# A two-layer decoder step on one core: the slot table of the experts made by narrow products and their token rows stored plainly, and the first quarters of h made on three engines

## The chip, the cores and the metric

The kernel runs on one core of one Trainium2 chip. Its engines are TensorE (PE, with PEld for its weight loads), VectorE (DVE), ScalarE (ACT), GpSimd (POOL) and SyncE (SP), which here only issues DMAs. The metric is the device time of one execution in microseconds (us); lower is better.

## The reference, cut to what matters

One inference step over 256 prompt tokens and 64 sample tokens (8 sequences of 8), so T = 320 token columns, through two layers of width 1024. All arrays are float32.

```python
for l in range(DEPTH):                                  # 2 layers
    sh1, sc1, gt1, sh2, sc2, gt2 = split(silu(c) @ w_ada[l] + b_ada[l], 6)
    h = x * (1 + sc1) + sh1                             # one scale and shift per sequence
    y = token_mixer(h, ...)                             # w_in (12 chunks of 256 columns), gMLP and HGRN2, w_out
    x = layer_norm(ALPHA * x + gt1 * y)
    h = x * (1 + sc2) + sh2
    if l == 0: f = swiglu(h, w_ff_gate, w_ff_up, w_ff_down)
    else:      f = moe_swiglu(h, ...)                   # below
    x = layer_norm(ALPHA * x + gt2 * f)

def moe_swiglu(h, w_router, e_gate, e_up, e_down):
    probs = softmax(h @ w_router)                       # 8 experts
    top_v, top_i = top_k(probs, 2);  top_v /= sum(top_v)
    combine = sum(one_hot(top_i) * top_v)               # [token, expert], two entries a token
    return sum(combine[:, e] * swiglu(h, e_gate[e], e_up[e], e_down[e]) for e in range(8))
```

## The kernel before

**Arithmetic.** Every large product is made of three products of rounded halves: `high x high + high x low + low x high`, where ACT writes the high half (`w_hi`, `act_hi`, a copy to the type fp32r) and DVE the low half (`w_lo`, `act_lo`, the difference). Weights come in chunks of 1 MiB: SP loads one into a slot of `raw_ring`, ACT and DVE split it into one of three slots of `w_hi` and `w_lo`, PE multiplies. SP loads a chunk only when the slot that it overwrites has been split, so it waits on `lo_ready`, the count of DVE's splits. For the chunks of `w_ada` (products of the conditioning vectors, not split) it waits on `ada_used`.

**The start.** PE multiplies eight chunks of `w_ada`, turns the token rows of x, and DVE makes the scale and shift of layer 0 from that (`modulation`, signal `mod_read`). Then `modulated` (ACT) and `modulate` (DVE) make h, in four quarters of two 128-row pieces: ACT the prompt columns, DVE the sample columns (signals `hp_ready`, `hs_ready`), ACT the high half (`h_hi`), DVE the low half (`h_lo`). In `win_first` PE starts on the first chunk of w_in when its low half (`make_lo(0)`) and the first quarter's low half are there, and takes the three products of each piece in turn. Two chunks of `w_ada` follow, then the second chunk of w_in. SP's list `order` says in which order chunks are loaded: after the first eight ada chunks and w 0, 1 come ada 8, w 2, ada 9, w 3, ada 10, 11. `w_rt`, the router's weights, are loaded ahead of all but the first four chunks, as rows of 8 floats.

**The experts.** The two sequences of steps around the change are the router (after layer 1's second norm) and the loop over the 8 experts, `experts`. Each expert works on up to 128 token slots. DVE writes `G[token, expert, slot]`, 0 or 1, by comparing each token's place (`posm`) with a row of numbers (`mark_slots`). Experts 0 and 1 get their tokens by products with G (`fill` with p = 0, from `tok_hi` and `tok_lo`, the halves of h by token rows). The later ones by an indirect DMA of POOL: h is kept in DRAM by token row (`h_rows`), `slot_token` holds the token number of each slot, and one DMA for each expert gathers 128 rows into `xrow`, which PE turns (`fill` with p > 0) and ACT and DVE split into `xg_hi` and `xg_lo`. For this POOL stores h twice after the router: the high halves plainly, and when those have landed the low halves with an adding DMA; six indirect DMAs then write 320 x 2 token numbers of 4 bytes to their places in the DRAM table `slot_tokens` (places worked out by DVE in `slot_places`), and one DMA reads the table back with its two indices exchanged.

At the end of each expert its output rows `y_hi`, `y_lo` (weighted by `wslot`) go back to the token columns by products with `GT[slot, token]` (`scatter`). GT is made once for each expert: PE multiplies G with `spread`, an identity of 128 columns beside 16 columns of combine weights (`token_map`: for each of three token tiles one product of 144, 144 and 80 columns), ACT copies 320 columns of it to GT, DVE adds up the weight columns to `wslot[:, e]`. Token map, the turned rows of later experts and the scatter share PSUM bank 0.

PE takes an expert's five full blocks of 512 columns and one of 256 in an order written out by hand in `experts`: gate, up, and one block later down. `used` in the lists of ACT and DVE splits the chunk three ahead at each use. The chunks numbered 0 to 6 are loaded ahead, before the loop starts; chunk 7 waits for the split of chunk 1.

Of the kernel before, what the change touches and what calls it, by code (L numbers as in the profile page):

```python
# [5 lines left out]
ALU = mybir.AluOpType  # L6
ACT = mybir.ActivationFunctionType
# [19 lines left out]
def hybrid_trunk(nc, x_prompt, x_sample, state_hgrn, c_prompt, c_sample, w_ada, b_ada, w_in, w_out,  # L27
# [31 lines left out]
    MAX_ROUNDS = NT  # L59
# [63 lines left out]
    order = [("ada", i) for i in range(8)] + [("w", 0), ("w", 1), ("ada", 8)]  # L123
    order += [("w", 2), ("ada", 9), ("w", 3), ("ada", 10), ("ada", 11)]
# [51 lines left out]
    with ExitStack() as ctx:  # L176
# [32 lines left out]
        slot_token = sb("slot_token", [P, MAX_ROUNDS, NE], I32)  # L209
        no_token = sb("no_token", [P, NE], I32)  # L210
        token_id = sb("token_id", [P, NT], I32)
        h_rows = nc.dram_tensor("h_rows", [T, D], F32, kind="Internal").ap()
        slot_tokens = nc.dram_tensor("slot_tokens", [MAX_ROUNDS * NE * P, 1], I32, kind="Internal").ap()
# [45 lines left out]
        with ExitStack() as c2:  # L259
# [27 lines left out]
            spread = sb("spread", [P, NT, P + 2 * NE], F32R, c=c2)  # L287
# [4 lines left out]
            place = sb("place", [P, 2, NT], I32, c=c2)  # L292
# [14 lines left out]
        with ExitStack() as c5:  # L307
            xg0 = [sb("xg0_hi", [P, KD, 2 * P], F32R, c=c5), sb("xg0_lo", [P, KD, 2 * P], F32R, c=c5)]
            aT_hi = sb("aT_hi", [P, 4, P], F32R, c=c5)
            aT_lo = sb("aT_lo", [P, 4, P], F32R, c=c5)  # L310
            GT = sb("GT", [P, T], F32R, c=c5)
        xg_hi, xg_lo = ([a[i] for a in (xg0, xg1)] for i in range(2))
# [102 lines left out]
        rt_row = signal("rt_row")  # L415
        spread_ready = signal("spread_ready", 2)
        rt_sub = signal("rt_sub")
        rt_exp = signal("rt_exp")
        router_dve = signal("router_dve")
        CHOSEN, PLACED = range(2)  # L420
# [22 lines left out]
        GT_mm = signal("GT_mm", NE)  # L443
        GT_read = signal("GT_read", NE)
        wsl_ready = signal("wsl_ready", NE)
# [88 lines left out]
        def _(sp):  # L534
# [76 lines left out]
        def _(pool):  # L611
# [7 lines left out]

            link(pool.memset(ident[:], 0.0))  # L620
# [6 lines left out]
            for i, h in enumerate(LEVELS):  # L627
# [27 lines left out]
            link(pool.iota(token_id[:], pattern=[[P, NT]], base=0, channel_multiplier=1))  # L655
            link(pool.memset(no_token[:], 0))
            link(pool.memset(slot_token[:], 0))
            pool.dma_start(slot_tokens.rearrange("(p c) n -> p (c n)", p=P),
                           slot_token[:].rearrange("p r e -> p (r e)")).then_inc(token_io.sem, 16)
            pool.memset(eps[:, 1:2], RMS_EPS).then_inc(consts.sem, 1)  # L660
            for l in range(DEPTH):

                if l == 0:
                    pool.wait_ge(hs_ready.sem, 1)
# [42 lines left out]
            pool.wait_ge(hp_ready.sem, hp_ready.at(DEPTH - 1, 7))  # L707
            for kk in range(KD):
# [3 lines left out]
            pool.wait_ge(h2_hi.sem, 2 * NT)  # L712
            pool.dma_start(h_rows[0:TP].rearrange("(t p) d -> p t d", p=P), tok_hi[:, 0:2, :].bitcast(F32)).then_inc(token_io.sem, 16)
            pool.dma_start(h_rows[TP:T], tok_hi[0:TS, 2, :].bitcast(F32)).then_inc(token_io.sem, 16)
            pool.wait_ge(token_io.sem, 16 * 3)
            pool.wait_ge(h2_lo.sem, 2 * NT)
            pool.dma_start(h_rows[0:TP].rearrange("(t p) d -> p t d", p=P), tok_lo[:].bitcast(F32),
                           accum_op=ALU.add).then_inc(token_io.sem, 16)
            pool.dma_start(h_rows[TP:T], tok_hi[TS:P, 2, :].bitcast(F32), accum_op=ALU.add).then_inc(token_io.sem, 16)
            pool.wait_ge(router_dve.sem, router_dve.at(0, PLACED))  # L720
            for j in range(2):
                for t, _, n in VTILES:
# [1981 lines left out]
```

## Time and profile before

| what | value |
|---|---|
| median of 3 runs | 1501.45 us (1497.73 to 1501.67) |
| the profiled execution | 1502.26 us, of which the span of the engines is 1500.5 us |
| PE busy | 1442.0 us, 96% |
| DVE, ACT, POOL busy | 1167.2, 908.1, 73.7 us |
| mean granted clock of PE | 0.984 |
| moved by DMA | 425.16 MB, mean 283 GB/s |
| first product of w_in | 40.04 us |
| router, about | 660 to 689 us |
| loop over the experts | 689.50 us to about 1482 us |

The times of rows count from the start of the span. The clock is given as a share of full speed: 1.00 is 2.4 GHz, 0.50 is 1.2 GHz. The idle time of an engine before a row stands in square brackets with what ended it.

### The profile page before, as it was taken

The page shows a single profiled execution, that of the slowest core. Times are in us where ns is not written, and L with a number is a line of the kernel's source. Part 1 is how long each engine was busy: PE and PEld are TensorE (multiplying, and loading weights), DVE is VectorE, ACT ScalarE, POOL GpSimd, SP SyncE. Part 2 cuts the span into 40 slices and gives each one's busy share as a digit, 9 for nine tenths or more (in the row PEclk, how much of TensorE's full clock was granted, in tenths as well). Part 3 has the DMA queues.
Part 4 walks back from the last instruction along what each step waited for, and adds up shares of the span by engine and source line. Part 5 has one row for each costly group of instructions (what it writes and reads, how often), then busy time and mean ns, then how long its engine had stood idle before and what let it go on. Part 6 is the DMA issues. An engine that isn't in the chain of part 4 may idle for free.

```text
span 1500.5 us, 24670 instructions
## 1 busy us (share of the span) xinstructions
PE 1442.0 (96%) x9688; PEld 1261.6 (84%) x9688; DVE 1167.2 (78%) x1254; ACT 908.1 (61%) x867; POOL 73.7 (5%) x107
## 2 busy tenths in 40 slices
PE   5999999999999999998899999999999999999995
PEld 4899889999998999867688888888888888888884
DVE  1556886665668667858789889898898898988988
ACT  1646455333334665645677777776767767777774
POOL 3000000000000100013100000000000000000000
PEclk9999999999999999998999999999999999999998
DMA  9994296634544634568999999999999999999997
GB/s 332 354 331 152 85 340 228 228 135 169 166 143 170 204 128 156 172 225 151 333 381 363 352 377 348 360 369 344 372 351 352 381 344 364 359 345 365 353 377 275
DMA packets 221191, 425.16 MB, mean 283 GB/s; under 512 B 8399, under 2 KB 80265, under 8 KB 221078
## 3 DMA queue, kind: packets, MB, share of 16 engines
q1 hardware_dynamic: 215670, 405.46, 77.2%
q0 software_dynamic: 5408, 18.13, 3.9%
q8 instruction: 79, 1.29, 0.4%
q14 instruction: 34, 0.28, 0.0%
HBM read 414.10 MB, written 9.45 MB: 282 GB/s over the span
## 4 chain that ended last, share of the span: by engine, by line
PE 74%; DVE 8%; DMA 4%; ACT 3%; issue 2%; DVEq 0%; ACTq 0%
PE bank L831 14%; PE bank L833 14%; PE bank L832 14%; PE bank L834 7%; PE bank L835 7%; PE bank L836 7%; DVE w_lo L1957 2%; DMA raw_ring<-in_e_up_dram 2%; DMA raw_ring<-in_e_down_dram 1%; PE bank L980 1%; PE bank L1399 1%; ACT w_hi L1643 1%; PE bank L853 1%; ACT w_hi L1555 1%; DVE w_lo L1948 1%
## 5 line engine op out<-in xcount | busy, mean ns | idle before, releaser
L1957 DVE TENSOR_TENSOR w_lo<-raw_ring,w_hi 128x2048 fp32r<-128x2048 f32 x261 | 597.4, 2290 | 86.3 <-ACT w_hi L1643 85.0
L1643 ACT ACTIVATE w_hi<-raw_ring 128x2048 fp32r<-128x2048 f32 x262 | 502.9, 1920 | 222.8 <-PE bank L833 185.1
L831 PE MATMUL bank<-w_hi,xg_hi 128*128 128x512 f32 (+1 forms) x768 | 293.0, 381 | 3.9 <-DVE xg_lo L2495 2.7
L833 PE MATMUL bank<-w_hi,xg_lo 128*128 128x512 f32 (+1 forms) x768 | 287.7, 375 | 0.0
L832 PE MATMUL bank<-w_lo,xg_hi 128*128 128x512 f32 (+1 forms) x768 | 287.1, 374 | 0.0
L834 PE MATMUL bank<-act_hi,w_hi 128*128 128x320 f32 x720 | 227.8, 316 | 6.5 <-DVE act_lo L2012 6.0
L835 PE MATMUL bank<-act_lo,w_hi 128*128 128x320 f32 x720 | 223.6, 311 | 0.0
L836 PE MATMUL bank<-act_hi,w_lo 128*128 128x320 f32 x720 | 223.6, 310 | 0.0
L1948 DVE TENSOR_TENSOR w_lo<-raw_ring,w_hi 128x2048 fp32r<-128x2048 f32 x65 | 148.5, 2287 | 66.0 <-ACT w_hi L1555 65.9
L831 PEld LDWEIGHTS bank<-w_hi,xg_hi 128*128 128x128 f32 x768 | 144.6, 188 | 29.0 <-DVE xg_lo L2495 3.3
L833 PEld LDWEIGHTS bank<-w_hi,xg_lo 128*128 128x128 f32 x768 | 144.4, 188 | 27.7
L832 PEld LDWEIGHTS bank<-w_lo,xg_hi 128*128 128x128 f32 x768 | 144.8, 188 | 23.6
L1555 ACT ACTIVATE w_hi<-raw_ring 128x2048 fp32r<-128x2048 f32 x65 | 123.9, 1906 | 55.4 <-PE bank L836 54.3
L834 PEld LDWEIGHTS bank<-act_hi,w_hi 128*128 128x128 f32 x720 | 136.3, 189 | 16.2 <-issue 7.1
L831 PE MATMUL bank<-w_hi,aT_hi 128*128 128x512 f32 x352 | 139.7, 397 | 5.1 <-DVE w_lo L1957 5.0
L833 PE MATMUL bank<-w_hi,aT_lo 128*128 128x512 f32 x352 | 138.4, 393 | 0.0
L832 PE MATMUL bank<-w_lo,aT_hi 128*128 128x512 f32 x352 | 138.2, 393 | 0.0
L835 PEld LDWEIGHTS bank<-act_lo,w_hi 128*128 128x128 f32 x720 | 136.4, 189 | 0.2
L836 PEld LDWEIGHTS bank<-act_hi,w_lo 128*128 128x128 f32 x720 | 136.2, 189 | 0.0
L831 PEld LDWEIGHTS bank<-w_hi,aT_hi 128*128 128x128 f32 x352 | 66.6, 189 | 19.9 <-DVE w_lo L1957 5.9
L833 PEld LDWEIGHTS bank<-w_hi,aT_lo 128*128 128x128 f32 x352 | 66.6, 189 | 14.6
L832 PEld LDWEIGHTS bank<-w_lo,aT_hi 128*128 128x128 f32 x352 | 66.7, 189 | 13.3
(406 smaller groups left out, 1866.3 us busy)
## 6 DMA issues: line engine op xcount, KB each, us to landing
raw_ring<-in_e_up_dram SPq DMA_DIRECT2D x89, 1024.0 KB, 5.3
raw_ring<-in_e_gate_dram SPq DMA_DIRECT2D x88, 1024.0 KB, 5.6
raw_ring<-in_e_down_dram SPq DMA_DIRECT2D x88, 1024.0 KB, 5.5
raw_ring<-in_w_ada_dram SPq DMA_DIRECT2D x24, 1024.0 KB, 8.2
raw_ring<-in_w_in_dram SPq DMA_DIRECT2D x24, 1024.0 KB, 7.0
raw_ring<-in_w_ff_gate_dram SPq DMA_DIRECT2D x11, 1024.0 KB, 5.3
raw_ring<-in_w_ff_up_dram SPq DMA_DIRECT2D x11, 1024.0 KB, 5.2
raw_ring<-in_w_ff_down_dram SPq DMA_DIRECT2D x11, 1024.0 KB, 4.8
```

The source lines that it names most:

```text
L831: pe.matmul(out, xh, wh, start=start, stop=False)
L832: pe.matmul(out, xh, wl, start=False, stop=False)
L833: return pe.matmul(out, xl, wh, start=False, stop=stop)
L834: pe.matmul(out, wh, xh, start=start, stop=False)
L835: pe.matmul(out, wh, xl, start=False, stop=False)
L836: return pe.matmul(out, wl, xh, start=False, stop=stop)
L853: last = pe.matmul(b[32 * g:32 * g + 32, 0:P], cT[:, KD // 2 * half + kk, :], w[:, kk, g * P:(g + 1) * P], start=(half == 0 and kk == 0), ...
L980: last = pe.matmul(score_rows(i, t)[:, h, :], Z[:, h, t0:t0 + n], Z[:, h, t0:t0 + n], start=True, stop=True)
L1555: act.activation(w_hi[:, i % SPL, :], slot, ACT.Copy).then_inc(hi_ready.sem, 1)
L1643: act.activation(w_hi[:, (NSPLIT + i) % SPL, :], moe_raw(i % NR), ACT.Copy).then_inc(hi_ready.sem, 1)
L1948: dve.tensor_tensor(w_lo[:, i % SPL, :], raw_slot(landed["w", i][0]), w_hi[:, i % SPL, :].bitcast(F32), ALU.subtract).then_inc(lo_ready.se ...
L1957: dve.tensor_tensor(w_lo[:, r, :], moe_raw(i % NR), w_hi[:, r, :].bitcast(F32), ALU.subtract).then_inc(lo_ready.sem, 1)
```

## The change

At the start, POOL makes the prompt and sample columns of the third and fourth quarter of h, ACT the prompt columns of the second, DVE those of the first and its high half too; the samples of the first two quarters stay with DVE. PE multiplies the high halves of w_in chunk 0 with both halves of h first, then one ada chunk, then the low halves of the chunk, so that `make_lo(0)` comes after the low halves of h on DVE. Before them PE makes 16 products of ones into bank 4 (`keep_busy`). `order` loads ada 8, 9, 10 ahead of w 2, and `w_rt` is loaded ahead of w 12.

At the router, POOL adds the halves of the prompt rows (DVE copies those of the samples) and stores the sums with plain DMAs; the adding DMAs, the six indirect ones, the table in DRAM and `slot_places` are gone. The token numbers come from `slot_map`: G multiplied with `slot_cols`, 18 columns (the token number twice, 8 weights, 8 low halves of weights), for all experts at once, in expert 0. GT is made on DVE by comparing `token_iota` with a slot's token number. Rows for expert e + 1 are turned in expert e, from expert 1 on.

```diff
-    order = [("ada", i) for i in range(8)] + [("w", 0), ("w", 1), ("ada", 8)]
-    order += [("w", 2), ("ada", 9), ("w", 3), ("ada", 10), ("ada", 11)]
+    order = [("ada", i) for i in range(8)] + [("w", 0), ("w", 1)] + [("ada", i) for i in (8, 9, 10)]
+    order += [("w", 2), ("ada", 11), ("w", 3)]
...
+            pe.wait_ge(vec_ready.sem, 1)
+            pe.wait_ge(consts.sem, 2)
+            keep_busy(bank[4], 16)
...
-            sp.dma_start(w_rt[:], tiled(w_router[0])).then_inc(rows_in.sem, 16)
             for n in range(4, len(loads)):
+                if loads[n][0] == ("w", NWIN):
+                    sp.wait_ge(rows_in.sem, 16 * NROWS)
+                    sp.dma_start(w_rt[:], tiled(w_router[0])).then_inc(rows_in.sem, 16)
                 load(*loads[n])
...
+            def first_quarters():
+
+                sh, sc = 0, KD
+                pool.wait_ge(mod_read.sem, mod_read.at(0, 0))
+                for kk in range(4, KD):
+                    link(pool.tensor_scalar(hmix[:, kk, 0:TP], xT[:, kk, 0:TP], modT[:, sc + kk, 0:1],
+                                            modT[:, sh + kk, 0:1], ALU.mult, ALU.add))
+                h_, x_ = (b[:, 4:KD, TP:T].rearrange("p k (b s) -> p k b s", s=DS) for b in (hmix, xT))
...
+                link(pool.tensor_tensor(h_, x_, scale, ALU.mult))
+                pool.wait_ge(hs_ready.sem, hs_ready.at(0, 1))
+                pool.wait_ge(hp_ready.sem, hp_ready.at(0, 1))
+                for a in (2, 3):
+                    ks = slice(2 * (a - 2), 2 * (a - 1))
+                    pool.sem_inc(hp_ready.sem, 1)
+                    pool.tensor_tensor(h_[:, ks], h_[:, ks], shift[:, ks], ALU.add).then_inc(hs_ready.sem, 1)
...
+            for i, (half, t) in enumerate(H2):
+                cols = slice(512 * half, 512 * half + 512)
+                if t < 2:
+                    dst = h_prompt[:, t, cols]
+                    pool.wait_ge(h2_lo.sem, i + 1)
+                    link(pool.tensor_tensor(dst, tok_hi[:, t, cols].bitcast(F32), tok_lo[:, t, cols].bitcast(F32), ALU.add))
+                else:
+                    dst = h_sample[TS * half:TS * half + TS, :]
+                    pool.wait_ge(h_copied.sem, half + 1)
...
+                    pool.dma_start(h_rows[P * t:P * t + P, cols], dst).then_inc(token_io.sem, 16)
...
+            pool.iota(token_iota[:], pattern=[[1, T]], base=0, channel_multiplier=0,
+                      allow_small_or_imprecise_dtypes=True).then_inc(consts.sem, 1)
...
-            act.activation(spread[:, 0:2, 0:P], ident[:].unsqueeze(1).to_broadcast([P, 2, P]), ACT.Copy)
+            act.wait_ge(consts.sem, 4 + DEPTH)
+            act.activation(slot_cols[:, :, 0:2], token_id[:].unsqueeze(2).to_broadcast([P, NT, 2]), ACT.Copy).then_inc(cols_ready.sem, 1)
...
+            def slot_map(rd):
+
+                pe.wait_ge(cols_ready.sem, 2)
+                pe.wait_ge(G_ready.sem, G_ready.at(rd, 1))
+                for e in range(NE):
+                    for t, t0, n in VTILES:
+                        last = pe.matmul(bank[0][:, MW * e:MW * (e + 1)], G[0:n, t, e, :], slot_cols[0:n, t, :],
+                                         start=(t == 0), stop=(t == NT - 1))
+                last.then_inc(map_mm.sem, 1)
...
-                    more = e < NE - 2
+                    more = 0 < e < NE - 1
...
+            def slot_rows(rd, e):
+
+                if e:
+                    dve.wait_ge(sc_mm.sem, sc_mm.at(rd, KD * e - 1))
+                dve.tensor_scalar(GT[:], token_iota[:], slot_id[:, e:e + 1], None, ALU.is_equal).then_inc(GT_ready.sem, 1)
```

PE's program around the first product of w_in, before (the last ada chunk of the start, two turns of its result, then the three products of the first piece):

```order
L853 MATMUL bank<-skdsp,cT 32x128 [waits raw_in5]
L853 MATMUL bank<-skdsp,cT 32x128 x15
L866 MATMUL bank<-ident,wide 128x36 [waits ada_row] x2
L834 MATMUL bank<-act_hi,w_hi 128x320 [waits lo_ready,h_lo]
L835 MATMUL bank<-act_lo,w_hi 128x320
L836 MATMUL bank<-act_hi,w_lo 128x320
```

The same place now, up to the first pair of products, and, after the dots, the end of chunk 0 (32 such products in all stand between):

```order
L875 MATMUL bank<-ident,wide 128x36 [waits ada_row] x2
L1062 MATMUL bank<-ones 128x128 [waits consts,vec_ready]
L1062 MATMUL bank<-ones 128x128 x15
L925 MATMUL bank<-act_hi,w_hi 128x320 [waits hi_ready,h_lo]
L926 MATMUL bank<-act_lo,w_hi 128x320
...
L862 MATMUL bank<-raw_ring,cT 32x128 [waits ada_row,raw_in2]
L862 MATMUL bank<-raw_ring,cT 32x128 x15
L931 MATMUL bank<-act_hi,w_lo 128x320 [waits lo_ready]
L931 MATMUL bank<-act_hi,w_lo 128x320 x15
```

The wait for the low half of the weights has moved from the first product to the last 16, and 16 products of ones stand ahead.

POOL's program behind the router, before (from the scaling of x for the last residual to the first gather of rows):

```order
L709 TENSOR_SCALAR xT<-xT,lnA 128x320 [waits hp_ready,hs_ready]
L709 TENSOR_SCALAR xT<-xT,lnA 128x320 x7
L713 DMA h_rows<-tok_hi 128x2x1024 [waits h2_hi]
L714 DMA h_rows<-tok_hi 64x1024
L717 DMA h_rows<-tok_lo 128x2x1024 [waits h2_lo,token_io]
L719 DMA h_rows<-tok_hi 64x1024
L723 DMA slot_tokens<-token_id,place 3072x1 [waits router_dve]
L723 DMA slot_tokens<-token_id,place 3072x1 x5
L726 DMA slot_token<-slot_tokens 128x24x1 [waits token_io]
```

POOL's program there now:

```order
L729 TENSOR_TENSOR accT<-tok_hi,tok_lo 128x512 [waits h2_lo]
L734 DMA h_rows<-accT 128x512 [waits pool_link]
L736 DMA h_rows<-accT 64x512 [waits h_copied]
L729 TENSOR_TENSOR accT<-tok_hi,tok_lo 128x512 [waits h2_lo]
L734 DMA h_rows<-accT 128x512 [waits pool_link]
L729 TENSOR_TENSOR accT<-tok_hi,tok_lo 128x512 [waits h2_lo]
L734 DMA h_rows<-accT 128x512 [waits pool_link]
L736 DMA h_rows<-accT 64x512 [waits h_copied]
L737 IOTA token_id 128x3
L739 IOTA token_iota 128x320 [waits pool_link]
L742 TENSOR_SCALAR xT<-xT,lnA 128x320 x8
```

The scaling of x stands behind the stores, and so do the two rows of numbers that ACT waits for. ACT's program ahead of the split of the first gathered rows is now:

```order
L1641 ACTIVATE tok_hi<-bank 128x512 [waits h2_T] x2
L1859 ACTIVATE slot_cols<-token_id 128x3x2 [waits consts]
L1948 TENSOR_LOAD rounds_i [waits rounds_ready]
L1867 ACT_TABLE_LOAD
L1867 ACTIVATE xg_hi<-bank 128x512 [waits gx_mm]
```

Where `slot_cols` stands, two copies of `ident` to `spread` stood before, which waited for nothing.

## Rows read from the trace of the kernel before

**Rows 1.** The page: busy time, share and instructions of each engine.
```profile
PE 1442.0 (96%) x9688; PEld 1261.6 (84%) x9688; DVE 1167.2 (78%) x1254; ACT 908.1 (61%) x867; POOL 73.7 (5%) x107
```

**Rows 2.** Timeline of PE at the start: start us, us, engine, line, operation [idle before].
```profile
32.08 1.08 PE L853 MATMUL bank<-skdsp,cT 128*32 128x128 f32 x32 [1.42 <-DMA skdsp<-in_w_ada_dram]
33.93 0.64 PE L866 MATMUL bank<-ident,wide 128*128 128x36 f32 x2 [0.43 <-ACT wide L1566]
40.04 0.63 PE L834 MATMUL bank<-act_hi,w_hi 128*128 128x320 f32 x1 [5.47 <-DVE act_lo L2012]
...
51.54 0.41 PE L834 MATMUL bank<-act_hi,w_hi 128*128 128x320 f32 x1
```

**Rows 3.** Windows at the start: busy times, PE's clock, DMA share, GB/s.
```profile
33.00:34.00 1.00, 0.57 (x11) 0.37 (x3) 0.00 (x0) 0.28 (x1) 0.00 (x0) 0.83 1.10 348
...
43.50:44.00 0.50, 0.50 (x4) 0.50 (x3) 0.50 (x1) 0.50 (x2) 0.00 (x0) 0.61 1.10 377
```

**Rows 4.** Timeline of ACT and DVE at the start.
```profile
35.01 1.91 ACT L1555 ACTIVATE w_hi<-raw_ring 128x2048 fp32r<-128x2048 f32 x1 [1.14 <-DMA raw_ring<-in_w_in_dram]
...
36.83 1.08 ACT L1622 ACTIVATE ze<-xT,modT 128x256 f32<-128x256 f32 x2
...
39.16 0.82 DVE L2012 TENSOR_TENSOR act_lo<-ze,act_hi 128x640 fp32r<-128x640 f32 x1
```

**Rows 5.** DMA packets from 16 to 22 us, then from 24 to 26 us.
```profile
DMA packets 1977, 1.59 MB, mean 264 GB/s; under 512 B 1201, under 2 KB 1387, under 8 KB 1977
DMA packets 384, 0.77 MB, mean 384 GB/s; under 512 B 9, under 2 KB 9, under 8 KB 384
```

**Rows 6.** Groups of POOL: count | busy us, mean ns | idle before.
```profile
L756 POOL TENSOR_TENSOR xtok<-xtok,ln_rows 128x512 f32<-128x512 f32 x2 | 2.9, 1486 | 66.5 <-ACT xtok L1928 66.5
L714 POOL DMA_DIRECT2D h_rows<-tok_hi  x1 | 0.6, 561 | 0.0
```

**Rows 7.** Timeline of PE in expert 0; the last row is token_map.
```profile
689.50 0.50 PE L831 MATMUL bank<-w_hi,xg_hi 128*128 128x512 f32 x1 [2.30 <-DVE xg_lo L2495]
...
721.49 0.79 PE L831 MATMUL bank<-w_hi,aT_hi 128*128 128x512 f32 x1 [5.04 <-DVE w_lo L1957]
...
738.96 0.57 PE L1438 MATMUL bank<-spread,G 128*128 128x144 f32 x3
```

**Rows 8.** DMAs issued from 689 to 721 us: count, KB each, us to landing.
```profile
raw_ring<-in_e_down_dram SPq DMA_DIRECT2D x2, 1024.0 KB, 16.9
...
slot_tokens<-token_id,place POOLq DMA_INDIRECT x6, 12.8
```

**Rows 9.** Timeline from the router to the first split of expert weights.
```profile
666.89 4.75 POOL L709 TENSOR_SCALAR xT<-xT,lnA 128x320 f32<-128x320 f32 x8 [12.29 <-ACT hf L1622]
...
671.15 0.52 DVE L2425 TENSOR_TENSOR lg<-lg,red 128x24 f32<-128x24 f32 x1
...
679.16 1.28 DVE L2415 TENSOR_TENSOR tok_lo<-bank,tok_hi 128x512 fp32r<-128x512 f32 x2
...
679.90 1.28 ACT L1828 ACT_TABLE_LOAD   x1
...
682.00 0.60 ACT L1828 ACTIVATE xg_hi<-bank 128x512 fp32r<-128x512 f32 x1 [0.81 <-PE bank L1361]
...
685.84 2.29 DVE L1957 TENSOR_TENSOR w_lo<-ahead_sil,w_hi 128x2048 fp32r<-128x2048 f32 x1 [0.95 <-issue]
```

**Rows 10.** Timeline of PE around token_map of expert 1.
```profile
836.37 0.39 PE L833 MATMUL bank<-w_hi,xg_lo 128*128 128x512 f32 x1
836.60 0.57 PE L1438 MATMUL bank<-spread,G 128*128 128x144 f32 x3
...
837.44 0.39 PE L832 MATMUL bank<-w_lo,aT_hi 128*128 128x512 f32 x1
```

**Rows 11.** A window of the loop: PE, PEld, DVE, ACT, POOL busy, clock, DMA share, GB/s.
```profile
1200.00:1300.00 100.00, 100.00 (x484) 83.45 (x483) 90.13 (x61) 73.80 (x54) 0.00 (x0) 1.00 1.00 358
```

**Rows 12.** Waits from 760 to 1440 us: us in total, times, longest us.
```profile
ACT w_hi L1643 <- DMA raw_ring<-in_e_up_dram: 10.1, 9, 1.8
```

More of the change, by code:

```diff
@@ L663, in _ @@
                 if l == 0:
-                    pool.wait_ge(hs_ready.sem, 1)
+                    first_quarters()
                 else:
@@ L1486, in experts @@
                         if b in (3, 4) and more:
-                            fill(rd, e // 2 + 1, 2 * (e % 2) + b - 3)
+                            fill(rd, (e + 1) // 2, 2 * ((e + 1) % 2) + b - 3)
+                        if b == 3 and e == 0:
+                            slot_map(rd)
                         if parts[b] == 2:
@@ L1610, in modulated @@
                 sh, sc = 3 * KD * i, 3 * KD * i + KD
-                for a in range(4):
+                for a in range(1 if (l, i) == (0, 0) else 0, 4):
                     if (l, i) == (0, 0):
@@ L2018, in modulate @@
                         dve.wait_ge(s_.sem, 16 * (l + 1))
-                for a in range(4):
+                for a in range(2 if (l, i) == (0, 0) else 4):
                     ks = slice(2 * a, 2 * a + 2)
@@ L2026, in modulate @@
                     if (l, i) == (0, 0) and a == 0:
-                        make_lo(0)
+                        for kk in range(2):
+                            last = dve.tensor_scalar(out[:, kk, 0:TP], xT[:, kk, 0:TP], modT[:, sc + kk, 0:1],
+                                                     modT[:, sh + kk, 0:1], ALU.mult, ALU.add)
+                        last.then_inc(hp_ready.sem, 1)
+                        dve.wait_ge(hp_ready.sem, hp_ready.at(0, 0))
+                        dve.wait_ge(hs_ready.sem, hs_ready.at(0, 0))
+                        dve.tensor_copy(act_hi[:, ks, :], out[:, ks, :]).then_inc(h_hi.sem, 1)
                         low(0)
@@ L2486, in _, with slots_known @@
-            slot_places()
+            link(dve.tensor_copy(slot_cols[:, :, 2:2 + NE], comb))
+            dve.tensor_tensor(slot_cols[:, :, 2 + NE:MW], comb, slot_cols[:, :, 2:2 + NE].bitcast(F32),
+                              ALU.subtract).then_inc(cols_ready.sem, 1)
+            def slots_known(rd):
+                table = bank[0][:, 0:MW * NE].rearrange("p (e c) -> p e c", c=MW)
+                weights = (bank[0][:, 2:2 + (MW + 1) * NE].rearrange("p (e c) -> p e c", c=MW + 1)[:, :, 0:2 * NE]
+                           .rearrange("p e (g n) -> p e g n", n=NE)[:, :, :, 0])
+                dve.wait_ge(map_mm.sem, map_mm.at(rd))
+                dve.tensor_copy(slot_ids[:], table[:, :, 0])
+                link(dve.tensor_copy(slot_id[:], table[:, :, 0]))
+                dve.tensor_reduce(wslot[:], weights, AX.X, ALU.add).then_inc(wsl_ready.sem, 1)
@@ L2610, in experts @@
                             mark_slots(b + 1)
+                        if e == 0 and b == 3:
+                            slots_known(rd)
+                            slot_rows(rd, 0)
                         if e == 4 and b == 1:
```

214 lines of the change are left out of this document (95 added, 119 removed).

## The prediction

> **What bounds the kernel now.** The page says that PE is busy 96% of the span [rows 1], so I looked for two things: stretches in which PE stands or runs slowly, and work on PE that can go away. The timeline of PE gives the first. At the start PE stands 5.47 us ahead of the first product of w_in, and before that 1.42 us for the last early chunk of w_ada [rows 2]; the windows show the clock falling in 33 to 34 us and returning in 43.5 to 44 us [rows 3]. In the loop a window of 100 us has PE busy for 100.00 us at full clock [rows 11]: there PE is the bound, and DVE (90%) and ACT (74%) follow it.
>
> The beginning of the loop is different. From 689.50 to token_map at 738.96 us [rows 7] PE takes 49.5 us. In that stretch stand 14 chunks of 12 products of 512 columns and two turns. A product costs 836.60 - 836.37 = 0.23 us (0.227 over longer runs), so the work is 14 x 12 x 0.227 + 2 x 0.5 = 39.1 us. 10.4 us are lost, 5.0 of them in one wait at 721.49 [rows 7]. What comes last there is a weight load: loads issued in that stretch land after 16.9 us, and beside them are six indirect DMAs that land after 12.8 us [rows 8].
>
> **The start.** w_rt is 128 x 8 = 1024 rows of 32 bytes, most of the 1201 small packets between 16 and 22 us; in these 6 us 1.59 MB move, where 384 GB/s would move 2.30 [rows 5]. That is 1.9 us of transfer lost, 1.6 by w_rt's share of the small packets. Loads behind it come earlier, but PE can gain only what it waited for: 1.4 us.
>
> Next, PE's 16 products of ones. Their price is not in the trace as such; the nearest row is token_map, fp32r products of few columns: from 836.37 to 837.44 is 1.07 us where two wide products take 0.455, so 368 columns cost 0.615 us, 1.66 ns a column, against 0.44 for wide ones [rows 10]. 16 x 128 columns are then 3.4 us at full clock and 6.8 at half; at the price of wide products 0.9 or 1.8. They begin at 33.93 + 0.64 - 1.4 = 33.2 us. The clock has fallen by then, and when PE resumed work at 40.04 it ran at half clock for 3.7 us more [rows 2, 3]: with the same 3.7 us at half clock, nine of the 16 run in them and seven at full, 5.4 us in all, so PE is free at 38.6, with the clock up (36.6 if the clock never fell, 40.0 if it stays down).
>
> The first quarter of h: DVE has the scale and shift at about 33.9. A two-input row of 640 columns takes 0.82 us [rows 4], 1.28 ns a column; two sample steps of 128, two prompt pieces of 256, high and low half of 640 are at most 2.6 us: 36.5. So PE starts at 38.6, bound by the ones. ACT makes the second quarter's prompt columns (1.08 us) [rows 4], POOL the rest: eight rows of 320 in 4.75 us [rows 9] make 0.48 us for 256 columns, four of these 1.9 us; the sample steps by the two-input row (1486 ns for 512) [rows 6] 1.5 us more. The low halves of the quarters follow at about 38.8, 39.6 and 40.4, each ahead of PE. Then, at 0.142 us a product: 32 products to 43.1, an ada chunk (1.08) to 44.2, 16 low products to 46.5 (their low half is written from 40.4 to 42.7), another ada chunk to 47.6. Before, chunk 1 began at 51.54 [rows 2]: 4.0 us gained.
>
> Against that speaks the sharing of DVE and POOL. In the router DVE's subtraction of 24 columns took 0.52 us, and its end, 671.67, is the end of POOL's eight scalings, 666.89 + 4.75 = 671.64 [rows 9]; I read it as held until POOL's instruction ended. The Trainium skill, "SBUF — State Buffer", section "Who interferes with whom", says that a VectorE instruction with two SBUF inputs, or one in a two-port mode, and a GpSimd instruction that reads SBUF fully block each other; the trace agrees at this place. DVE's and POOL's quarters overlap in just such instructions. By taking turns each can lose some 2 us, of which the ones hide most; I take 0.8 us off: **3.2 us** (bounds 1.5 and 5). The wait at POOL's later DMA of ws is covered, since PE needs it two chunks on. PE is busy without a gap afterwards, so the gain stays.
>
> **The router and the first product of the experts.** Removed on DVE are the eleven small steps of slot_places; added are two copies of sample rows (about 0.65 each by the low halves, 1.28 for two) [rows 9]. Two new waits matter. POOL's first additions take 1486 ns [rows 6] instead of the scaling's 0.6; the second is released by the low half that DVE writes just ahead of the subtraction, and holds it until about 672.4: the router is 0.8 us later. And ACT's small copy to slot_cols waits for POOL's last row of numbers. Behind that copy on ACT are its table load (1.28) and the first split of gathered rows, which started at 682.00 [rows 9]; DVE's low halves and PE's first product wait for those. POOL can store the first sample rows at 679.16 + 0.65 + 0.65 + 0.8 = 681.3; then four DMA issues (0.56), two additions (1.49) and the two rows of numbers (0.7, by the scaling of as many columns) take 5.9 us: 687.2. ACT: 0.25 + 1.28 + 2 x 0.6 = 689.9; DVE's second low half 0.65 and the signals: PE starts at **691.0**, 1.5 us later than before. Without any blocking it would be 689.4.
>
> From there the weights' loads meet only plain stores, which are issued by 687. The low half of chunk 1, then the last rows' low half, hold PE once more, 1.2 us; the rest runs at PE's pace with the clock up: 691.0 + 1.2 + 39.1 + 0.5 = 731.8 against 738.96, a gain of **7.2 us** (bounds 3, if half the loss comes from other loads, and 11).
>
> **The loop.** Eight token maps at 0.615 us go: 4.9 us. Slot_map adds 24 products of 18 columns: by columns 0.7 us, by token_map's 0.2 for each 4.9; with the same weight load and a shorter stream I take half, 2.4. **2.5 us** net (0 to 4.2). The turns of later rows only move. DVE's comparison for GT (320 columns at no more than 1.28 ns, 0.4 us) replaces a small sum, ACT loses two copies; both hide behind PE, with 10 and 26 us free in 100 [rows 11].
>
> The Trainium skill, "TensorE: Matmul & The Clock Gate", section "Wait — 56ns, not 53.3ns?", gives N / 2.4 ns plus 2.5 for a warm product. By it a token map would cost 0.16 us and the sum would lose most of the 2.5 us; the row says 0.615 for these fp32r operands, and the row is used. By the page's rule the time would be about 1491, inside the forecast's own span below; I give it 1 in 10 of that case.
>
> **Sum.** 3.2 + 7.2 + 2.5 = 12.9 us from the profiled execution's 1502.26 gives 1489.4; that execution is 0.8 us above the median of the runs, so I forecast **1488.6 us**.
>
> **Rivals.** *The store chain on POOL becomes the bound.* If each of POOL's issues and additions from 681 on is held by DVE (whose split of a weight chunk, 2.29 us, has two SBUF inputs [rows 9]), the rows of numbers come 3 to 4 us later, and the start of the loop gains 3.5 instead of 7.2: 1492. For it: the single held row. Against: DVE itself waits for ACT then.
>
> *DMA takes over in the loop.* DMA's share is 1.00 at 358 GB/s [rows 11], and ACT waited for loads nine times, 10.1 us in all [rows 12]. If DMA can't go faster, the 2.5 us of the loop are lost and some of the 7.2: 1493. Against: 384 GB/s at the start [rows 5].
>
> *More is gained.* No blocking on DVE, first product at 689.4, no second wait, 5 us at the start, slot_map at 0.7: 5 + 10.5 + 4.2 = 19.7, so 1482.
>
> *Slower.* The one mechanism is ACT's wait for POOL. It makes the kernel slower once the rows of numbers come more than 13 us after 687, past 700. The DMAs that POOL issued before landed after 12.8 us [rows 8], so such a length is possible on its queue: if six DMA issues took 2 us each and each addition twice its time, POOL would end near 700 and ACT's splits, the loads behind them and PE with them: 1503 to 1506.
>
> *The start does nothing.* If the ones run at half clock throughout and POOL's quarters are late by 2 us, PE reaches chunk 1 no earlier than before: 1492.
>
> **Chances.** Forecast 0.45; POOL's chain 0.15, DMA 0.10, no gain at the start 0.08, more 0.15, slower 0.04, no change to be measured 0.03. A measurement here can tell 0.3%, 4.5 us, from no change. Faster 0.92, same 0.04, slower 0.04. The likeliest case spans 1485 to 1492; with the neighbours the range is 1480 to 1496.
>
> **What would show it.** In the profile after: chunk 1 of w_in at 47 to 49 us, with PE's clock up at the first product; no stretch below 200 GB/s between 692 and 730; token map's three products gone and 24 narrow ones in expert 0 within 0.7 to 4.9 us; ACT's copy to slot_cols right after POOL's last row of numbers, near 687, and PE's first expert product near 691 (shifted by the gain at the start, so 688); token-map's place 42 us behind it instead of 49.5. It is wrong if loads still land after 15 us there, if the ones end later than 40 us, or if ACT's copy comes past 692.

## The result and the profile after

The changed kernel takes 1507.9 us (median of 7 runs, 1505.16 to 1510.09), the kernel before 1499.62 us in the runs beside them (7 runs, 1497.33 to 1501.67). The ratio is 1.0051, 95% interval 1.0038 to 1.0065: slower by 0.5%, where 13 us less were forecast.

The page of the changed kernel, engines' busy time, to be read beside [rows 1]:

```profile
PE 1452.4 (97%) x9704; PEld 1264.1 (84%) x9704; DVE 1172.4 (78%) x1247; ACT 900.8 (60%) x843; POOL 74.4 (5%) x109
```

PE is busy 10.4 us longer, with 16 more products (the ones; slot_map's 24 take the place of as many). The timeline of PE at the start (start us, us, engine, line, operation, idle time before) answers to [rows 2]:

```profile
31.38 1.08 PE L862 MATMUL bank<-skdsp,cT 128*32 128x128 f32 x32 [1.47 <-DMA skdsp<-in_w_ada_dram]
...
33.68 3.65 PE L1062 MATMUL bank<-ones 128*128 128x128 f32 x16
37.77 0.64 PE L925 MATMUL bank<-act_hi,w_hi 128*128 128x320 f32 x1 [0.44 <-DVE act_lo L2044]
38.21 0.47 PE L926 MATMUL bank<-act_lo,w_hi 128*128 128x320 f32 x1
38.48 0.47 PE L925 MATMUL bank<-act_hi,w_hi 128*128 128x320 f32 x1
...
49.88 0.42 PE L843 MATMUL bank<-act_hi,w_hi 128*128 128x320 f32 x1
```

Chunk 1 of w_in begins at 49.88 instead of 51.54. The products of the first quarters come 0.27 us apart at half the clock; from 43 us on they come 0.147 apart. The router, on ACT and POOL, answers to [rows 9]:

```profile
682.43 0.40 POOL L739 IOTA token_iota<- 128x320 f32 x1
...
682.87 0.21 ACT L1859 ACTIVATE slot_cols<-token_id 128x6 fp32r<-128x6 f32 x1 [8.27 <-POOL token_iota L739]
683.92 1.28 ACT L1867 ACT_TABLE_LOAD   x1 [0.84 <-issue]
```

ACT's copy does wait for POOL's last row of numbers, as the prediction said; the first expert product follows 4.4 us behind that row's end (forecast 3.8). Now PE from the first expert product on, for [rows 7]; the row at 729.49 is the first product of the 15th chunk, where the 14 chunks counted in the prediction are done:

```profile
687.19 0.51 PE L840 MATMUL bank<-w_hi,xg_hi 128*128 128x512 f32 x1 [3.43 <-DVE xg_lo L2539]
...
729.49 0.40 PE L840 MATMUL bank<-w_hi,aT_hi 128*128 128x512 f32 x1
...
738.35 4.15 PE L1472 MATMUL bank<-slot_cols,G 128*128 128x18 f32 x24
742.44 0.50 PE L840 MATMUL bank<-w_hi,xg_hi 128*128 128x512 f32 x1
...
743.11 0.63 PE L842 MATMUL bank<-w_hi,xg_lo 128*128 128x512 f32 x1
743.54 0.63 PE L840 MATMUL bank<-w_hi,xg_hi 128*128 128x512 f32 x1
...
1481.61 0.39 PE L842 MATMUL bank<-w_hi,aT_lo 128*128 128x512 f32 x1
```

The 14 chunks take 42.3 us, the early stall is gone: the weights' loads issued there land after some 5 us, where [rows 8] have 16.9. And yet the loop's last product starts 794.4 us after its first (1481.61 - 687.19), where before it was 789.5 (1479.04 - 689.50). So the 7.7 us gained up to 729 us, and 4.9 more, are lost again between 729 and 1482 us. The window of the loop says how, beside [rows 11]:

```profile
1200.00:1300.00 100.00, 100.00 (x475) 82.24 (x474) 89.25 (x62) 71.95 (x51) 0.94 (x1) 1.00 1.01 358
```

PE has no idle time and the clock is at 2.4 GHz, as before, but in 100 us it does 475 products instead of 484. So it is the products that take longer. Their duration in a row is modelled; the measure used here is the distance from start to start. A stretch in expert 2 of the changed kernel:

```profile
899.75 0.40 PE L840 MATMUL bank<-w_hi,xg_hi 128*128 128x512 f32 x1
...
902.33 0.39 PE L842 MATMUL bank<-w_hi,xg_lo 128*128 128x512 f32 x1
```

and two of the kernel before, one of them in expert 2 as well:

```profile
871.82 0.39 PE L831 MATMUL bank<-w_hi,aT_hi 128*128 128x512 f32 x1
...
874.31 0.39 PE L833 MATMUL bank<-w_hi,aT_lo 128*128 128x512 f32 x1
...
886.70 0.40 PE L832 MATMUL bank<-w_lo,xg_hi 128*128 128x512 f32 x1
...
889.04 0.39 PE L833 MATMUL bank<-w_hi,xg_lo 128*128 128x512 f32 x1
```

### The profile page after: what moved, and what is told of

Same layout as the page of the kernel before. It is cut to its first block, busy times and chain, and to the rows that moved or that the text cites. A ratio compares the mean times of both kernels' runs of the same rounds, so it can differ in the third digit from the quotient of the medians.

```text
span 1503.4 us, 24649 instructions
## 1 busy us (share of the span) xinstructions
PE 1452.4 (97%) x9704; PEld 1264.1 (84%) x9704; DVE 1172.4 (78%) x1247; ACT 900.8 (60%) x843; POOL 74.4 (5%) x109
## 4 chain that ended last, share of the span: by engine, by line
PE 78%; DVE 7%; ACT 3%; issue 2%; DMA 1%; POOL 0%; DVEq 0%; ACTq 0%; POOLq 0%
PE bank L840 16%; PE bank L842 16%; PE bank L841 16%; PE bank L843 7%; PE bank L844 7%; PE bank L845 7%; PE bank L1436 1%; PE bank L1011 1%; DVE w_lo L1989 1%; PE bank L862 1%; ACT w_hi L1590 1%; DMA raw_ring<-in_e_down_dram 1%; DVE w_lo L1980 1%; PE bank L1491 1%; PE bank L1492 1%
## 5 line engine op out<-in xcount | busy, mean ns | idle before, releaser
L841 PE MATMUL bank<-w_lo,xg_hi 128*128 128x512 f32 (+1 forms) x768 | 290.5, 378 | 0.0
L843 PE MATMUL bank<-act_hi,w_hi 128*128 128x320 f32 x704 | 221.7, 315 | 0.7 <-issue 0.5
L844 PE MATMUL bank<-act_lo,w_hi 128*128 128x320 f32 x704 | 217.6, 309 | 0.0
L845 PE MATMUL bank<-act_hi,w_lo 128*128 128x320 f32 x704 | 217.5, 309 | 0.0
L1590 ACT ACTIVATE w_hi<-raw_ring 128x2048 fp32r<-128x2048 f32 x65 | 123.8, 1904 | 61.6 <-PE bank L845 54.0
L843 PEld LDWEIGHTS bank<-act_hi,w_hi 128*128 128x128 f32 x704 | 132.6, 188 | 10.2 <-issue 6.3
L844 PEld LDWEIGHTS bank<-act_lo,w_hi 128*128 128x128 f32 x704 | 132.7, 189 | 0.2
L845 PEld LDWEIGHTS bank<-act_hi,w_lo 128*128 128x128 f32 x704 | 132.6, 188 | 0.0
```

The costliest lines, as they stand in the source:

```text
L841: pe.matmul(out, xh, wl, start=False, stop=False)
L843: pe.matmul(out, wh, xh, start=start, stop=False)
L844: pe.matmul(out, wh, xl, start=False, stop=False)
L845: return pe.matmul(out, wl, xh, start=False, stop=stop)
L1590: act.activation(w_hi[:, i % SPL, :], slot, ACT.Copy).then_inc(hi_ready.sem, 1)
```

## The experiments

Each of these products has a stationary operand of 128 x 128 numbers (here xg0, xg1 or aT), which PEld loads ahead of it, and a moving one of 512 columns (here w_hi or w_lo). Three theories. **Theory 1:** the distance between products depends on where their operands start in the partition, and the change moved them. **Theory 2:** the loads set the loop's pace. **Theory 3:** the change's own new work and waits in the loop cost the time. In the table the starts in a partition are given in bytes past a multiple of 256, as the programs place the tiles; the distances are means between starts of successive 512-column products, of experts 0 (xg0) and 2 (xg1, aT), gaps over 1.2 times the median left out; the ratio is that of times to the kernel before on the same chip.

| kernel | w_hi, w_lo | xg0, aT | xg1 | ns: xg0, xg1, aT | ratio (95%) |
|---|---|---|---|---|---|
| before | 128 | 128 | 32 | 228.2, 233.2, 228.9 | 1 |
| changed | 128 | 224 | 224 | 234.2, 234.0, 234.3 | 1.0051 (1.0038 to 1.0065) |
| after_all_64 | 128 | 0 | 0 | 232.7, 232.4, 232.2 | 1.0000 (0.9992 to 1.0009) |
| after_as_before | 128 | 0 | 32 | 232.7, 233.2, 232.4 | 1.0012 (1.0002 to 1.0021) |
| before_xg1_64 | 128 | 128 | 64 | 227.8, 229.6, 227.6 | 0.9969 (0.9958 to 0.9980) |
| before_none_64 | 128 | 160 | 96 | 233.0, 233.0, 233.1 | 1.0036 (1.0023 to 1.0049) |
| before_all_384 | 128 | 128 | 128 | 228.1, 228.5, 227.4 | 0.9980 (0.9969 to 0.9991) |
| after_all_384 | 128 | 128 | 128 | 227.9, 228.5, 227.1 | 0.9955 (0.9941 to 0.9969) |
| after_all_odd | 160 | 160 | 160 | 227.6, 228.5, 227.1 | 0.9946 (0.9930 to 0.9962) |

**Moving the tiles, first round.** The edits are unused tiles; after_all_64 has the first, after_as_before both, before_xg1_64 the second, before_none_64 both:

```diff
+        pad_mix = sb("pad_mix", [P, 8])
         mixer = ExitStack()
...
+            pad_hf = sb("pad_hf", [P, 8], c=c2)
             with ExitStack() as c4:
                 hf = sb("hf", [P, KD, T], c=c4)
```

Expected of after_all_64: 

> The changed kernel with one unused 32-byte tile ahead of act_hi, so that act_hi, xg0, aT and xg1 all begin at multiples of 64 bytes in their partitions (in the changed kernel all of them begin 32 bytes past one). Theory 1 (start address): the 2,976 products of 512 columns in the loop go from 234 ns apart to 227, 20.5 us less; the 384 products of 256 columns go from 117 to 120, 1 us more, those of the mixers add about 1.5 more; 1490 us (1485 to 1496). Theory 2 (the loads set the loop's pace): the products come 227 apart, but ScalarE waits for loads in the time that this frees; 1500 to 1506. Theory 3 (the change's own new work and waits in the loop): products stay 234 apart; 1506 to 1510.

Expected of after_as_before: 

> The changed kernel with two unused 32-byte tiles, one ahead of act_hi and one ahead of hf: xg0 and aT begin at a multiple of 64 bytes and xg1 begins 32 past one, as in the kernel before. It is the change without its shift of addresses. Theory 1: 2,016 products of the loop (all of aT's, and those of experts 0, 1, 4, 5) go from 234 to 227 ns, 13.9 us less, narrow products give 2.5 back: 1496 us (1491 to 1500). Theory 2: 1500 to 1506. Theory 3: 1506 to 1510.

Expected of before_xg1_64: 

> The kernel before with one unused 32-byte tile ahead of hf, so that xg1 (and hf, xrow) begin at a multiple of 64 bytes too. Theory 1: the products of experts 2, 3, 6 and 7 whose stationary operand is xg1, 960 of them, go from 233 to 227 ns: 5.5 us less, 1494 us (1492 to 1497). Theory 2: no gain that can be measured, 1498 to 1500. Theory 3 has nothing to do with it: 1499.6.

Expected of before_none_64: 

> The kernel before with two unused 32-byte tiles, ahead of act_hi and of hf: act_hi, xg0, aT and xg1 all begin 32 bytes past a multiple of 64, as in the changed kernel, and nothing else of the change is there. Theory 1: 2,016 products go from 227 to 234 ns, 13.9 us more, narrow ones take 2.5 back: 1511 us (1506 to 1514). Theory 2: a part of it is hidden by waits for loads that were there, 1501 to 1506. Theory 3: 1499.6.

Measured: 1501.93, 1503.86, 1496.87 and 1507.86 us, against 1501.96 of the kernel before beside them. The two edits of the kernel before settle the direction: 64 unused bytes alone, in two places, make it 5.9 us slower, and 32 bytes 5.1 us faster, with no instruction changed. Theory 3 has no place for either; theory 2 allowed some slowing, but no gain. The sizes were missed: before_none_64 was forecast 11 us slower. Its 2,016 products with xg0 and aT come some 5 ns further apart than before, not 7, which makes 9 us; the narrow ones give 0.8 back, and the first 14 chunks of the loop, which wait for loads in both kernels, take no longer than before (49.5 against 50.0). So the loop is 6.2 us longer (795.7 against 789.5). after_all_64 gained 0.5% on the changed kernel instead of 1.2%, its products still 232.5 ns apart though all their stationary operands start at multiples of 64, and after_as_before came 8 us above its forecast, with its xg0 and aT at a multiple of 64. "A multiple of 64" is not the rule.

**Which rule.** In the probe, groups like these stand behind PE's last own product:

```diff
+            for i in range(36): pe.matmul(bank[3][:, 0:512], tok_lo[:, 0, 8 + 256 * (i % 2):136 + 256 * (i % 2)], tok_lo[:, 1, 0:512], start=True, stop=True)
+            for i in range(36): pe.matmul(bank[3][:, 0:512], tok_lo[:, 0, 8 + 256 * (i % 2):136 + 256 * (i % 2)], tok_lo[:, 1, 8:520], start=True, stop=True)
```

Expected of probe: 

> The kernel of after_all_384 with groups of 36 products added behind the last of PE's own work, each group on a line of its own; the other engines are all but done then, so nothing else reads or writes SBUF beside them. Stationary and moving operand are slices of tok_lo (its rows begin 128 bytes past a multiple of 512, as those of w_hi do), with start addresses stepped by 32 bytes for the stationary one (moving at 128 past), then for the moving one by 32, 64 and 128 bytes, and by 16 and 4 bytes; one set with 256 moving columns. Theory 1a (the stationary operand's start address alone): the groups differ as in the loop, 227 ns at 384 past, 234 at odd multiples of 32, and the moving operand's start does nothing. Theory 1b (where the two operands stand to each other): the best distance moves along with the moving operand's start. Theory 1c (traffic of other engines on the same addresses): all groups alike here, at the shortest distance.

PE's timeline of the probe; us of 36 products:

```profile
1498.56 8.33 PE L1571 MATMUL bank<-tok_lo 128*128 128x512 f32 x36
1506.73 8.55 PE L1572 MATMUL bank<-tok_lo 128*128 128x512 f32 x36
1515.12 8.56 PE L1573 MATMUL bank<-tok_lo 128*128 128x512 f32 x36
...
1548.71 8.40 PE L1577 MATMUL bank<-tok_lo 128*128 128x512 f32 x36
1556.94 8.56 PE L1578 MATMUL bank<-tok_lo 128*128 128x512 f32 x36
1565.34 8.33 PE L1579 MATMUL bank<-tok_lo 128*128 128x512 f32 x36
...
1632.12 8.57 PE L1587 MATMUL bank<-tok_lo 128*128 128x512 f32 x36
1640.52 8.36 PE L1588 MATMUL bank<-tok_lo 128*128 128x512 f32 x36
...
1657.11 8.41 PE L1590 MATMUL bank<-tok_lo 128*128 128x512 f32 x36
1665.36 8.33 PE L1591 MATMUL bank<-tok_lo 128*128 128x512 f32 x36
```

L1571 to L1579 hold the moving operand and step the stationary one; L1571 has them alike, L1572, L1573, L1577, L1578 and L1579 have it 32, 64, 192, 224 and 256 bytes further. From start to start (to the next line's row, also where dots stand for it) a group takes 8.17 us with both alike (226.9 ns a product), 8.39 and 8.40 at 32 and 64, 8.23 at 192 (228.6), 8.40 at 224, and 8.17 again at 256. L1587 moves the moving operand alone by 32 bytes: 8.40. L1588 moves both by 32: 8.20. L1590 moves the moving one alone by 64, so that the stationary one is 64 behind, the same as 192 ahead: 8.25; L1591 moves both by 64: 8.17. So it is the place of the two operands to each other in 256 bytes that counts (theory 1b). From 1500 us on DVE, ACT and POOL have no busy time there and DMA moves 1 GB/s at most, so 1c falls. The table agrees: alike 227 to 229, 64 behind 229.6, all else 232 to 234.

The Trainium skill, "SBUF — State Buffer", section "Who interferes with whom", lists two read ports for PE, one for the moving operand and one for weight loads, as independent, and says that PE never waits on anyone. These rows differ by 6 ns a product with no other engine at work, and the measurement decides: the time depends on where PE's two operands stand to each other, so its two reads are not independent here. What inside does it no row shows.

**The rule in the loop.** Edit: 32 unused bytes ahead of w_hi and 160 ahead of act_hi, no multiple of 64 anywhere.

Expected of after_all_odd: 

> The changed kernel with 32 unused bytes ahead of w_hi and 160 ahead of act_hi: w_hi, w_lo, act_hi, xg0, xg1, aT, y_hi, G and GT all begin 160 bytes past a multiple of 256, so none at a multiple of 64, but stationary and moving operands begin at the same place in 256 bytes. Theory 1b (where the two operands stand to each other, as the groups of products behind the loop showed): 228 ns as in after_all_384, 0.9955 of the kernel before. Theory 1a (each operand wants a multiple of 64): 233 to 234 ns, 1.005 of before.

Measured 0.9946, 227.1 to 228.5 ns. Theory 1b, in the loop too.

**The change at equal addresses.** 160 unused bytes ahead of act_hi in the changed kernel, 96 ahead of hf in the one before; then the change in two halves, each at the same addresses: start_only_384 takes the hunks of the loads' order, w_rt, first_quarters, the first products and keep_busy; router_only_384 all others.

Expected of after_all_384: 

> The changed kernel with one unused tile of 160 bytes ahead of act_hi, the place of the three tiles that the change took out: act_hi, xg0, aT and xg1 all begin 384 bytes past a multiple of 512, as act_hi, xg0 and aT do in the kernel before. Theory 1 in the form that the first four runs leave (the distance between products depends on the start address in more than its last 64 bytes: 228 ns at 384 past, 230 at 320, 232.5 at 256, 233 to 234 at odd multiples of 32): 228 ns for all 2,976 wide products, so 13 us less than with all at 256: 0.991 of the kernel before, if the loads keep up. Theory 2 (the loads set the pace as soon as products are shorter): products 228 ns apart, but the time that this frees is waited away; 0.997 to 1.000 of before.

Expected of before_all_384: 

> The kernel before with one unused tile of 96 bytes ahead of hf, so that xg1 too begins 384 bytes past a multiple of 512. It is what the changed kernel at the same addresses is to be compared with. Theory 1: 960 products from 233 to 228 ns, 0.9965 of before. Theory 2: 0.997 as with xg1 at 320, or less of a gain.

Expected of start_only_384: 

> The kernel before at the addresses of before_all_384 with only the start of the change: the order of the first loads, w_rt's load moved, first quarters of h on three engines, high-weight products first, PE's products of ones. The trace of the changed kernel has chunk 1 of w_in 1.7 us earlier; so 1.7 us less than before_all_384 if the gain stays (theory 1, everything else waits for PE); nothing, if the loop's loads set the end (theory 2).

Expected of router_only_384: 

> The changed kernel at the addresses of after_all_384 with the start of the kernel before: only the slot table by narrow products, the plain stores of token rows and what hangs on them. Theory 1: the early stall of the loop (10 us) is gone and 8 token maps are replaced by 24 narrow products of 4 us in all: 6 to 9 us less than before_all_384. Theory 2: 0 to 3 us less, since the loads that were late at the loop's beginning are waited for later.

Measured: 1493.45, 1498.66, 1495.97 (0.9964, 0.9952 to 0.9975) and 1494.81 us (0.9964, 0.9951 to 0.9977), the kernel before 1500.93. By medians the start is worth 2.7 us (1.7 were expected), the rest 3.9 (expected 6 to 9), both together 5.2; the intervals are some 2 us either way, so the halves are not told from each other, only each from nothing. after_all_384 was expected at 0.991 and came at 0.9955: its products are as short as expected and its loop is 12.0 us shorter than that of after_all_64 (779.7 against 791.7; 13 expected), but in the traces its first expert product comes 2.8 us later (688.97 against 686.16), and the rest is open. Against the changed kernel as it was, the 160 bytes are worth 0.0096, 14.4 us; by the loop's own length 794.4 - 779.7 = 14.7 us. PE and the windows of after_all_384:

```profile
688.97 0.50 PE L841 MATMUL bank<-w_hi,xg_hi 128*128 128x512 f32 x1 [3.71 <-DVE xg_lo L2540]
...
730.46 0.39 PE L841 MATMUL bank<-w_hi,aT_hi 128*128 128x512 f32 x1
...
739.09 4.15 PE L1473 MATMUL bank<-slot_cols,G 128*128 128x18 f32 x24
743.17 0.50 PE L841 MATMUL bank<-w_hi,xg_hi 128*128 128x512 f32 x1
...
1468.64 0.39 PE L843 MATMUL bank<-w_hi,aT_lo 128*128 128x512 f32 x1
```

```profile
740.00:745.00 5.00, 5.00 (x25) 4.40 (x26) 3.58 (x3) 1.20 (x1) 0.00 (x0) 0.90 1.02 406
745.00:750.00 5.00, 5.00 (x19) 3.99 (x18) 0.23 (x1) 2.18 (x2) 0.00 (x0) 0.76 0.73 270
1200.00:1300.00 100.00, 99.99 (x485) 83.80 (x484) 91.10 (x62) 73.06 (x51) 0.94 (x1) 1.00 1.02 364
```

The last window answers theory 2: with shorter products the loads run at 364 GB/s, where the changed kernel and [rows 11] have 358 in the same window. ACT waits longer for loads, but it has the room:

```profile
ACT w_hi L1683 <- DMA raw_ring<-in_e_gate_dram: 14.2, 18, 1.5
ACT w_hi L1683 <- DMA raw_ring<-in_e_up_dram: 10.6, 10, 1.6
ACT w_hi L1683 <- DMA raw_ring<-in_e_down_dram: 7.7, 7, 2.5
```

(32.5 us in all from 740 to 1480; the changed kernel had 19.4 in the same stretch), while PE's waits for w_lo come to 2.6 us in the whole loop.

**Slot_map.** The two windows from 740 to 750 show the clock at each of its two levels for a part of the time: after 4.1 us of narrow products the clock fell to half, and nine wide products came some 427 ns apart (743.11 to 743.54 in the changed kernel), 1.8 us more than at 228. So the map in one piece costs 5.9 us. In map_in_four it is cut:

```diff
-            def slot_map(rd):
+            def slot_map(rd, i):
...
-                for e in range(NE):
+                for e in (2 * i, 2 * i + 1):
...
                         if b == 3 and e == 0:
-                            slot_map(rd)
+                            slot_map(rd, 0)
...
                         gate_up(rd, e, "up", b, 0)
+                        if b == 3 and e == 0:
+                            slot_map(rd, 1)
```

Expected of map_in_four: 

> The kernel of after_all_384 with slot_map's 24 narrow products cut into four groups of six, with one chunk's wide products between them, and DVE's reading of the table one block later. In one piece they take 4.1 us, and the nine wide products behind them come 427 ns apart at half clock, 1.7 us more. Theory: it is the uninterrupted stretch of narrow products that is followed by the half clock; in four groups the clock stays, and the time is 1.7 us less than that of after_all_384 (0.999 of it). Rival: the clock falls there whatever stands between; no difference, or the half clock comes at another place.

The same windows of map_in_four:

```profile
740.00:745.00 5.00, 5.00 (x24) 4.15 (x24) 3.69 (x3) 3.12 (x2) 0.00 (x0) 1.00 1.02 387
745.00:750.00 5.00, 5.00 (x25) 4.22 (x24) 4.28 (x2) 2.80 (x4) 0.00 (x0) 1.00 1.02 342
```

The clock stays at 2.4 GHz, so it is the uninterrupted stretch that the half clock follows; a group of six takes 1.0 us. PE begins the 32nd chunk 93.8 us after its first product instead of 95.9. Of these 2.1 us 1.2 are gone at the scatters of expert 0 and the rest in expert 5, and the last chunk begins at 777.3 against 777.2. In expert 0's scatters PE waits for DVE's accT and y_lo rows, 0.7 us; the rest of that loss isn't explained by a row. The time, 0.9938 of before (0.9924 to 0.9953), can't be told from after_all_384, so the 1.7 us expected are not shown. Like all versions with both operands at equal places and the change in them, it is faster than both kernels.

**The ones.** no_ones is after_all_384 without them:

```diff
-            keep_busy(bank[4], 16)
```

Expected of no_ones: 

> The kernel of after_all_384 without PE's 16 products of ones at the start. In the changed kernel these end at 37.3 us, and the first product of w_in is released at 37.8 by DVE's first low half; the clock is still at half until 43. Theory (the ones fill a wait that DVE sets anyway): first product and chunk 1 within 0.3 us of where they were, same time. Rival (the ones bring the clock up, as the prediction had it): chunk 1 later by 1 to 3 us, and the time as much longer.

PE of no_ones:

```profile
37.60 0.61 PE L926 MATMUL bank<-act_hi,w_hi 128*128 128x320 f32 x1 [4.10 <-DVE act_lo L2044]
...
49.52 0.41 PE L844 MATMUL bank<-act_hi,w_hi 128*128 128x320 f32 x1
```

The first product comes at the same time, released by DVE. Chunk 1 is 0.9 us later than in after_all_384 (48.60), but 0.4 earlier than in the changed kernel with the ones (49.88). The granted clock is back at 2.4 GHz at 40.8 us in after_all_384, 42.8 in no_ones and 43.1 in the changed kernel, so the spread goes with the clock, with and without the ones. The time is 0.9944 of before (0.9929 to 0.9960), not told from after_all_384. The ones filled a wait that was DVE's; whether they are worth the 0.9 us is open.

## Why the prediction was wrong, step by step

**The step that failed** is the price of a wide product. "0.227 over longer runs" was read in the kernel before and multiplied with the products of the changed one, as if a product of the same shape cost the same. It costs 234 ns there. By the means of each expert, xg0's 960 products lost 5.6 to 6.0 ns each and aT's 1,056 some 6, 12 us together, about all the forecast gain; the loop shows 14.7 us between all products at 234 and all at 228. No rival had it, though rows of expert 2 beside those of expert 1 in [rows 10] would have shown that one shape had two prices, and the tiles that go were in the diff. It is not the whole miss: at equal addresses the change gains 5.2 us by medians, not 12.9, and the steps below say what else was off.

**The start, 3.2 us.** Near in size, wrong in working, so in part luck. In the profiled execution chunk 1 gained 1.7 us, at equal addresses 3.2 (48.60 against 51.77, where the clock came back 2.3 us earlier than in the changed kernel); by medians the start is worth 2.7. But the ones took 3.65 us, not 5.4, and did not bind: DVE's low half did. The clock was not up at the first product; it came back near 43 us. And w_rt's removal moved the last early chunk by 0.7 us (31.38 against 32.08), not 1.4.

**The router, 1.5 us later.** Right in the changed kernel: it came to the router 3.8 us ahead (its first product there at 657.07 against 660.88) and left it 2.3 ahead (687.19 against 689.50). At equal addresses the step costs 2.4: from the router's first product to the experts' first are 31.1 us in after_all_384 and router_only_384, 28.7 in before_all_384. DVE's subtraction, held by POOL's addition, took 1.07 us instead of the 0.52 of [rows 9]; that agrees with what the Trainium skill says in "SBUF — State Buffer", section "Who interferes with whom", of VectorE and GpSimd.

**The early stall, 14 chunks in 40.8 us.** Right in the main: 42.3 at 234 ns a product, 41.5 at 228 (730.46 - 688.97); before 50.0, which has expert 0's token map in it. But the 1.2 us that the prediction added for a second wait of PE went elsewhere: PE waited 0.2 us, and the clock, which was to stay up, was at 1.2 GHz from 688.3 to 691.7 us, so that the near size is in part luck. And the loads did pause, at 8 GB/s and less from 704 to 708 us, where no stretch below 200 was forecast; PE did not wait for it.

**The loop, 2.5 us.** Mis-sized. The token maps were worth 0.7 us an expert (97.0 against 96.3 us a period at equal addresses), 5.2 in all for 4.9. Slot_map was priced at 2.4 us and cost 5.9: 0.17 us a product, close to the 0.2 of token_map's 144 columns, and the half clock behind it. The shorter stream saved little; the weight loads of both take 182 to 189 ns each. The Trainium skill, "TensorE: Matmul & The Clock Gate", section "Wait — 56ns, not 53.3ns?", with N / 2.4 ns plus 2.5, would put 18 columns at 10 ns, an estimate from its formula; its floors for small products, about 25 ns, or 62 with the hardware's decoding off, lie below the row too. The row's 0.17 us decides.

**The rivals.** "DMA takes over" fell with 364 GB/s. "POOL's chain" and "slower by ACT's wait" did not come: POOL was done at 682.83, with the kernel's lead of 3.8 us about as forecast (687.2). The kernel did come out slower, but by neither of them.

**The sum at equal addresses.** Of the two profiled executions the one with the change is 3.2 us ahead at chunk 1, 1.8 at the router's first product (657.89 against 659.66), 0.6 behind at the experts' first (688.97 against 688.33), 6.7 ahead at the 15th chunk (730.46 against 737.19) and 8.1 at the end (spans 1490.2 and 1498.3). The 1.4 us lost ahead of the router go with 3.4 us at half clock near 143 us, which the other execution doesn't have. Behind the 15th chunk seven token maps less and slot_map more would cost 1.3 us, yet 1.4 are gained; no step of the prediction accounts for those 2.7, and by medians the whole gain is 5.2.

## What to carry to other kernels

A change that adds or removes a tile can move every tile that is placed behind it: compare the start addresses of TensorE's operands, and give the stationary and the moving one of wide products the same place in 256 bytes, before the kernel's time is put down to what the change does. Where PE is never idle, count products per window; if the count falls at full clock, the distance from start to start is the number to look at, by tile. Narrow products with a weight load each can cost nearly as much as much wider ones (0.17 us for 18 columns, 0.2 for 144), and 24 of them in a row had a half clock behind them.

## What was not expected of the hardware

- For 512-column fp32r products, 226.9 to 227.8 ns with both operands alike in 256 bytes, some 229 with the stationary one 64 behind, 232 to 234 at the other distances tried (multiples of 32, and 16 and 4 bytes).
- With 256 columns it is the other way round: 119.7 ns in the loop where operands are alike, 117.3 in the changed kernel, and 113.3 in before_xg1_64 with the stationary one 64 behind. The probe has 119.5 alike and 117 to 119 elsewhere, 117.9 with 64 behind, so the 113.3 hangs on something more that no row shows.
- 24 products of 18 columns took 4.1 us at 2.4 GHz, and the granted clock went to 1.2 GHz behind them; with wide products after every six it did not.
